# Decoder trunk on eight cores: more raw weight slots, and another order of loads, clears and splits at the start

### What is the reference?

```python
def rms_norm(x, g):
    return x * lax.rsqrt(jnp.mean(x * x, axis=-1, keepdims=True) + EPS) * g
...
    h = jnp.concatenate([meta, x], axis=1)                     # 16 meta tokens + 1024
    u = rms_norm(h, g_mix[i]) @ w_in[i]                        # 1024 -> 2560
    c_b, c_c, c_x, p_in, q, k, v = jnp.split(u, SPLITS, axis=-1)
    y_conv = c_b * causal_dwconv(c_c * c_x, w_conv[i])
    y_pool = multiscale_pool(p_in, w_pool[i], pool_scale[i])
    y_attn = stick_breaking_attention(to_heads(q), to_heads(k), to_heads(v))
    h = h + jnp.concatenate([y_conv, y_pool, y_attn], axis=-1) @ w_out[i]
    m = rms_norm(h, g_mlp[i]) @ w_up[i]                        # 1024 -> 4096
    h = h + jnp.square(jax.nn.relu(m)) @ w_down[i]
return rms_norm(h, g_final)[:, N_META:]
```

### Which lines change?

Four raw slots are added: three in new space and one in a region that is free once the values are done. Chunks up to the queries use 4 slots as before, those of the middle stage use 8 instead of 4, and the late ones 15 instead of 11. The eight columns of norm weights all travel in `head`, and `vec` is loaded last of the opening loads. SyncE waits for `head` to land before it issues the load of the second channel block of x and what follows. GpSimd clears `q_hi` and `q_lo` only after the first low split of the value weights. ScalarE's split of chunk 6 waits for all low parts of x. VectorE splits the first pool chunk before it copies `r_row` out of PSUM instead of after.

```diff
--- before.py
+++ after.py
@@ -67,7 +67,7 @@
 
 HEAD_X = 272
 HEAD_G = BANK + HEAD_X
-HEAD_W = HEAD_G + 8
+HEAD_W = HEAD_G + D // P
 ROW_RING = 4
 ROW_OWN, ROW_META, ROWS = NB, NB + 1, NB + 2
 
@@ -100,7 +100,6 @@
     KF = region(2 * 352 * 4)
     RING = region(3 * 2 * CW * 4)
     RAW = region(4 * CW * 4)
-    CONST = region(0)
     HI_LO = 2 * CW * 4
     RING_B = 3
     RING_C = 7
@@ -178,10 +177,11 @@
     raw = [at(f"raw{i}", [P, CW], F32, RAW + i * 4096) for i in range(4)]
     raw += [at(f"raw{i}", [P, CW], F32, KR + (i - 4) * 4096) for i in range(4, 7)]
     raw += [at(f"raw{i}", [P, CW], F32, KR + 2 * KHALF + (i - 7) * 4096) for i in range(7, 11)]
+    EXTRA = region(3 * CW * 4)
+    raw += [at(f"raw{i}", [P, CW], F32, EXTRA + (i - 11) * 4096) for i in range(11, 14)]
+    raw += [at("raw14", [P, CW], F32, AR + 28672)]
     ring_deep = ring_c + [ring_b[n % RING_B] for n in range(OUT_AT, DEEP_AT)]
     RING_DEEP = len(ring_deep)
-
-    cursor[0] = CONST
 
     def const(name, shape, dt):
         n = 1
@@ -208,10 +208,13 @@
 
     H_SPLITS = range(MLP_AT, MLP_AT + 6)
     RAW_AT = DEEP_AT + 1
-    RAW_DEEP = (4, 5, 6, 0, 7, 8, 9, 10, 1, 2, 3)
+    RAW_RING = (11, 12, 13, 14, 0, 1, 2, 3)
+    RAW_DEEP = (4, 5, 6, 11, 12, 13, 14, 0, 1, 2, 7, 8, 9, 10, 3)
 
     def raw_slot(n):
-        return n % 4 if n < RAW_AT else RAW_DEEP[(n - RAW_AT) % len(RAW_DEEP)]
+        if n < POOL_AT:
+            return n % 4
+        return RAW_RING[(n - POOL_AT) % len(RAW_RING)] if n < RAW_AT else RAW_DEEP[(n - RAW_AT) % len(RAW_DEEP)]
 
     def raw_before(n):
         return max((i for i in range(n) if raw_slot(i) == raw_slot(n)), default=None)
@@ -244,7 +247,7 @@
         return head[:, ATTN:ATTN + w] if i == 0 else x_raw[:, k, c0:c0 + w]
 
     def x_gain(k):
-        return head[:, HEAD_G:HEAD_G + 1] if k == 0 else vec[:, G_MIX + k:G_MIX + k + 1]
+        return head[:, HEAD_G + k:HEAD_G + k + 1]
 
 
     TILES = [(7, 6, 5), (4,), (3,), (2,), (1,), (0,), (-1,)]
@@ -395,7 +398,9 @@
                     sp_eng.wait_ge(wv_lo_done, 2 * before + 2)
                 elif before is not None:
                     sp_eng.wait_ge(lo_done, split_rank(before))
-                elif raw_slot(n) >= 4:
+                elif raw_slot(n) == 14:
+                    sp_eng.wait_ge(v_ready, NB + 1)
+                elif 4 <= raw_slot(n) < 11:
                     sp_eng.wait_ge(z_ready, NT if raw_slot(n) < 7 else SLOTS)
                 sp_eng.dma_start(raw[raw_slot(n)][:], w_all[n]).then_inc(raw_loaded[raw_slot(n)], 16)
 
@@ -413,12 +418,13 @@
             for i in range(1, FIRST):
                 load_x(i)
             sp_eng.dma_start(raw[0][:, ATTN:CW], w_all[0, :, ATTN:CW]).then_inc(raw_loaded[0], 16)
+            sp_eng.wait_ge(head_loaded, 16)
             load_x(FIRST)
-            sp_eng.dma_start(vec[:], vecs).then_inc(vec_loaded, 16)
             for j in range(1, V_CHUNKS):
                 load_chunk(j)
                 load_x(FIRST + 2 * j - 1)
                 load_x(FIRST + 2 * j)
+            sp_eng.dma_start(vec[:], vecs).then_inc(vec_loaded, 16)
             sp_eng.wait_ge(consts_made, 1)
             for g in range(len(WINDOWS)):
                 r = (g % 2) * HD
@@ -464,6 +470,7 @@
 
             nc.gpsimd.affine_select(out=neg_f[:], in_=neg_f[:], compare_op=ALU.is_gt, fill=0.0, base=1,
                                     pattern=[[-1, P]], channel_multiplier=1).then_inc(consts_made, 1)
+            pool.wait_ge(wv_lo_done, 1)
             for q in (q_hi, q_lo):
                 nc.gpsimd.memset(q[:].bitcast(F32), 0.0).then_inc(consts_made, 1)
             def split_k(u):
@@ -541,8 +548,6 @@
                     act.wait_ge(raw_loaded[raw_slot(k // 2)], loaded(k // 2))
                 if k >= 1:
                     nc.scalar.activation(wv_hi[:, k, :], value_raw(k), ACT.Copy).then_inc(wv_hi_done, 1)
-                if k == 1:
-                    act.wait_ge(vec_loaded, 16)
                 for i, (kk, c0, w) in enumerate(X_PARTS):
                     if kk != k:
                         continue
@@ -556,6 +561,7 @@
             act.wait_ge(ms_ready, 1)
             nc.scalar.activation(r_tok[:], r_tok[:], ACT.Sqrt).then_inc(sd_ready, 1)
             split_hi(5)
+            act.wait_ge(x_lo_done, len(X_PARTS))
             split_hi(6)
             act.wait_ge(r_tok_made, 1)
             act.wait_ge(sq_made, ROWS)
@@ -726,8 +732,6 @@
                     dve.wait_ge(wv_first_made, 1)
                 else:
                     dve.wait_ge(wv_hi_done, k)
-                if k == 1:
-                    dve.wait_ge(vec_loaded, 16)
                 nc.vector.tensor_tensor(wv_lo[:, k, :], value_raw(k), wv_hi[:, k, :].bitcast(F32), ALU.subtract).then_inc(wv_lo_done, 1)
                 for i, (kk, c0, w) in enumerate(X_PARTS):
                     if kk != k:
@@ -748,6 +752,7 @@
             dve.wait_ge(consts_made, 8)
             nc.vector.tensor_copy(neg_tri[:], neg_f[:]).then_inc(tri_made, 1)
             nc.vector.memset(ones_bf[:], 1.0).then_inc(pad_made, 1)
+            dve.wait_ge(vec_loaded, 16)
             for i, column in enumerate((PAD0, PADM)):
                 nc.vector.tensor_scalar(pad_bf[:, i, :], ident_bf[:], vec[:, column:column + 1], None, ALU.mult).then_inc(pad_made, 1)
 
@@ -778,10 +783,11 @@
             dve.wait_ge(v_meta_made, 1)
             nc.vector.tensor_tensor(v_meta[0:N_META, :], v_meta[0:N_META, :], psum[0:N_META, 2, :], ALU.add).then_inc(v_meta_made, 1)
             split_lo(Q_AT + 3)
+            split_lo(POOL_AT)
             for i, (bank, c0, w) in enumerate(ROW_CUTS):
                 dve.wait_ge(row_ready, 1)
                 nc.vector.tensor_copy(r_row[:, c0:c0 + w], psum[:, bank, 0:w]).then_inc(r_ready, 1)
-            for n in range(POOL_AT, POOL_AT + RING_B):
+            for n in range(POOL_AT + 1, POOL_AT + RING_B):
                 split_lo(n)
             dve.wait_ge(r_ready, len(ROW_CUTS))
 
@@ -1339,7 +1345,7 @@
         head = np.zeros((P, HEAD_W), np.float32)
         head[:, :ATTN] = w_all[0, :, :ATTN]
         head[:, ATTN:HEAD_G] = xt[:, 0, :HEAD_X]
-        head[:, HEAD_G] = v[:, G_MIX]
+        head[:, HEAD_G:] = v[:, G_MIX:G_MIX + KT]
         in_maps.append({"head": head, "xt": xt,
                         "x_rows": rows, "vecs": v, "w_pool": np.ascontiguousarray(np.asarray(w_pool)[0]),
                         "g_final": np.asarray(g_final), "w_all": w_all})
```

### What did one profiled run look like?

One profiled execution on the slowest core, in us unless ns is written; L12 is line 12 of the kernel. 1 busy time (PEld: TensorE's weight loads), 2 busy tenths in 40 slices (PEclk: granted clock), 3 DMA queues, 4 the chain that ended last, 5 costly groups with the idle time before them and its releaser, 6 DMA issues.

```text
span 287.8 us, 3858 instructions; the slowest of 8 cores (285.8 to 287.8 us)
## 1 busy us (share of the span) xinstructions
PE 272.6 (95%) x1424; PEld 226.0 (79%) x1424; DVE 182.7 (63%) x243; ACT 173.3 (60%) x242; POOL 43.9 (15%) x56
## 2 busy tenths in 40 slices
PE   6799999989999999999999999997999999999981
PEld 2588888669999999999979765775888888888850
DVE  4568315256831343337766945999997798868882
ACT  3476768563122463426747875768869687758762
POOL 6000000110023223222112220008101101011000
PEclk9999999999999999999999999999999999999997
DMA  7999797427402200020427899869999999999911
GB/s 151 296 329 328 273 293 259 148 73 219 149 0 73 75 0 2 0 73 9 137 78 208 286 296 303 297 216 282 335 266 322 347 346 343 323 298 332 332 57 73
DMA packets 17074, 59.18 MB, mean 206 GB/s; under 512 B 2320, under 2 KB 2448, under 8 KB 17056
## 3 DMA queue, kind: packets, MB, share of 16 engines
q1 hardware_dynamic: 17056, 58.94, 64.5%
HBM read 58.41 MB, written 0.52 MB: 205 GB/s over the span
## 4 chain that ended last, share of the span: by engine, by line
PE 77%; DMA 12%; DVE 4%; ACT 3%; POOL 1%; issue 1%; SPq 0%; ACTq 0%; DVEq 0%
PE psum L1092 18%; PE psum L993 14%; PE psum L1231 11%; DMA raw<-w_all 10%; PE psum L1254 7%; PE psum L1121 5%; PE psum L1159 4%; PE psum L1087 3%; PE psum L1135 3%; PE psum L1146 3%; PE psum L1177 2%; DMA x_raw<-xt 2%; PE psum L1015 2%; DVE rc_lo L717 2%; PE psum L1041 1%; POOL m_buf L516 1%
## 5 line engine op out<-in xcount | busy, mean ns | idle before, releaser
L717 DVE TENSOR_TENSOR rc_lo<-raw,rc_hi 128x1024 fp32r<-128x1024 f32 x49 | 58.9, 1240 | 11.6 <-ACT rc_hi L528 11.3
L717 DVE TENSOR_TENSOR rb_lo<-raw,rb_hi 128x1024 fp32r<-128x1024 f32 x39 | 46.9, 1221 | 21.0 <-ACT rb_hi L528 20.4
L528 ACT ACTIVATE rc_hi<-raw 128x1024 fp32r<-128x1024 f32 x49 | 50.1, 1058 | 8.8 <-DMA raw<-w_all 8.8
L1092 PE MATMUL psum<-xt_hl,rb_hi 128*128 128x352 f32 (+2 forms) x224 | 52.0, 318 | 1.3 <-DVE rb_lo L717 1.0
L528 ACT ACTIVATE rb_hi<-raw 128x1024 fp32r<-128x1024 f32 x39 | 40.5, 1056 | 14.6 <-PE psum L1092 10.7
L1092 PEld LDWEIGHTS psum<-xt_hl,rb_hi 128*128 128x128 f32 x224 | 37.9, 188 | 1.9 <-DVE rb_lo L717 1.4
L1092 PE MATMUL psum<-xt_hl,rb_lo 128*128 128x352 f32 (+2 forms) x112 | 35.3, 315 | 0.0
L993 PE MATMUL psum<-wv_hi,xt_hl 128*128 128x512 f32 x112 | 35.1, 393 | 0.1
L516 POOL TENSOR_TENSOR m_buf<-m_buf 128x512 f32<-128x512 f32 x8 | 13.2, 1648 | 85.0 <-ACT m_buf L687 85.0
L993 PEld LDWEIGHTS psum<-wv_hi,xt_hl 128*128 128x128 f32 x112 | 21.1, 188 | 5.2 <-issue 0.5
L993 PE MATMUL psum<-wv_lo,xt_hl 128*128 128x512 f32 x56 | 22.0, 392 | 0.0
(11 more groups left out here) (192 smaller groups left out, 537.8 us busy)
## 6 DMA issues: line engine op xcount, KB each, us to landing
raw<-w_all SPq DMA_DIRECT2D x91, 512.0 KB, 9.1
row<-x_rows SPq DMA_DIRECT2D x9, 512.0 KB, 6.4
x_raw<-xt SPq DMA_DIRECT2D x7, 520.0 KB, 11.8
x_tok<-x_rows SPq DMA_DIRECT2D x1, 512.0 KB, 4.7
g_final_b<-g_final SPq DMA_DIRECT2D x1, 512.0 KB, 9.6
out<-o_buf SPq DMA_DIRECT2D x2, 256.0 KB, 2.6
head<-head SPq DMA_DIRECT2D x1, 396.0 KB, 3.1
x_raw<-xt SPq DMA_DIRECT2D x1, 256.0 KB, 6.5
```

The source lines that it names most:

```text
L528: nc.scalar.activation(parts(n)[0], raw[raw_slot(n)][:], ACT.Copy).then_inc(hi_done, 1)
L717: nc.vector.tensor_tensor(lo, raw[raw_slot(n)][:], hi.bitcast(F32), ALU.subtract).then_inc(lo_done, 1)
L1092: ins = nc.tensor.matmul(dst, w, x, start=(k == 0 and i == 0), stop=(k == KT - 1 and i == len(passes) - 1))
```

### How long did it take before?

| | us |
|---|---|
| timed runs: median (lowest to highest) of 3 | 298.4 (290.48 to 314.28) |
| the profiled execution's own time | 289.5 |
| its span, slowest core | 287.8 |
| TensorE matmul busy | 272.6 (95%) |
| VectorE busy | 182.7 (63%) |
| ScalarE busy | 173.3 (60%) |
| GpSimd busy | 43.9 (15%) |
| HBM traffic | 205 GB/s over the span |

### What happened to the run time?

The kernel now needs 1.0% less time.

The kernel after takes 288.79 us in the median of 17 runs (287.14 to 297.19), the kernel before, timed beside it, 292.99 us (290.48 to 314.28). The ratio of those runs is 0.9896, with a 95% interval of 0.9872 to 0.9921: about 3.0 us faster. The profiled execution of the kernel after took 287.22 us; its slowest core (core 3) has a span of 285.5 us.

A forecast was written before the change was run, and what follows sets the result against it. The prediction took TensorE as the bound, busy 272.6 of 287.8 us. From 289.5 us it took 2.5 + 1.0 + 0.8 = 4.3, giving 285.2, and chose 286 us, 8 in 10 between 283 and 297.

The forecast's parts named there:

- The starting point: Base of the sum: the profiled execution's 289.5 us, with the lowest timed run 1 us higher.
- sum of 4.3 us: All gains together: 2.5 us before the meta matmuls, 1.0 us in the first pool unit, 0.8 us from raw slots.
- the opening: From first weights copy to channel block 1: shorter waits bring TensorE there some 3 us sooner, 2.5 us kept.
- the slots: Late weight chunks: four more chunks loaded in the idle middle cover TensorE's 0.8 + 0.3 us split waits, gaining 0.8 us.
- The cap that the prediction set: Before the meta matmuls: v saves begin at 48.27 us whatever TensorE does, so only 2.5 us are kept.
- The pool unit: First pool unit: splitting before the r_row copies removes TensorE's wait for rb_lo, 1.0 us.
- The 1.9 us wait for m_buf stays: In the MLP: TensorE's 1.9 us wait for m_buf was expected to remain unchanged.

### Why was the prediction wrong in its size?

**What changed the time.** The main cause is the four raw slots. In the kernel before, the arrival of the last weight chunks set the end on five of the eight cores: they took 13.7 to 14.6 us from the last transpose to TensorE's end, against 11.6 us without a wait. (On the other three the granted clock had fallen earlier, as described below; they came to this point at least 1.6 us later for it, and took 11.6 us.) From 220 to 250 us the DMA engines moved 343 GB/s without a gap, that is one chunk of 512 KB (524,288 bytes) in 1.53 us, while TensorE in the MLP takes 8 chunks in 11.4 us, 1.43 us each. TensorE gains on the loads with each chunk, and when the chunks in store are used up it waits. The old slots also kept the store small: between 185 and 195 us, with SyncE waiting for free slots, the DMA engines were busy for 0.70 of the time on the slowest core, against 0.97 with the new slots. The last chunk landed at 274.7 us in the mean of the cores before, at 269.5 us with the slots alone, at 274.3 us with the order changes alone and at 267.6 us with both. With both, TensorE needs 11.6 us from the last transpose to its end on every core.

With the slots alone the mean span of the eight cores fell by 3.6 us over the timed runs, with both parts by 3.8 us, with the order changes alone by 1.9 us. The time is that of the slowest core, and moved less: ratio 0.9931 with the slots alone, 0.9931 with the order changes alone, 0.9896 with both. The sharpest proof is one operation moved. The first squaring of the MLP was given to ScalarE. The kernel before stayed at 0.9994, though TensorE passed the second transpose 2.1 us earlier; the kernel after fell from 0.9896 to 0.9791. So 2 us won near the start of the MLP are lost with the old slots and kept with the new ones. Why the order changes win something with the old slots is not shown.

**The starting point.** The prediction set out from the profiled execution's 289.5 us and a lowest timed run 1 us above it. The median run of the kernel before takes 291.6 us. The prediction's sum of 4.3 us taken from there is 287.3 us; the prediction said 286 us and the measurement 288.45 us. About half of the miss is this step. The other half is the sum, 4.3 us where about 3 us were won, and that sum is nearer than its terms: the opening (2.5 us) was far too high and the slots (0.8 us) far too low.

**The step that failed: the opening, forecast at 2.5 us, won nothing that shows.** The forecast took two waits of the profile before, for the third piece of x and for the norm weights, out of TensorE's time up to channel block 1 of x. That the copy of the first weights would fall from 2.08 to 0.7 us was right in kind (it took 0.43 us), and so was TensorE's earlier start, 5.06 instead of 6.00 us in the mean. But channel block 1 starts at 13.16 us in the mean of the cores in both kernels. The forecast read one core: the slowest core of the profile before reached block 1 at 13.99 us, the latest of the eight, whose others had 12.59 to 13.32 us. And what TensorE wins at the start it now spends waiting for data: on six of the eight cores 0.4 to 2.1 us for the third piece of x, on four of them 0.7 to 2.2 us for x of channel block 1, whose load is issued at 3.98 us instead of 2.65 us; no core waits for neither. The sum took away two waits without asking when the bytes behind them land. With the old opening put back in the kernel after, block 1 started at 13.29 us, and the mean span over three timed runs was 283.2 us, against 284.0 us. With only SyncE's wait for the first transfer taken out of the kernel after, block 1 started at 12.97 us. The cap that the prediction set, the v saves from 48.27 us on, never came into play: it let the meta matmuls start at 50.3 us, and they started at 51.87 us in the mean, 51.93 us before. The opening was not tried alone in the kernel before, where a small gain of it stays possible.

**The pool unit, forecast at 1.0 us, was right.** The forecast took away TensorE's wait for the low half of the first pool chunk. From the first meta matmul to the first pool matmul it is 11.88 us before and 10.71 us after in the mean of the cores, and the 1.0 us wait for rb_lo is gone on all eight. Nearly all of the 1.2 us by which the kernel after is ahead at this point is won here. With the order changes and the old slots the last stretch, from the last transpose to TensorE's end, took 13.1 us, as before.

**The other step that failed: the slots, forecast at 0.8 us, were undersized.** The prediction priced them by the waits of the slowest core, 0.8 + 0.3 us. That is too little even for that core: its last stretch took 13.7 us, 2.1 us more than the 11.6 us without a wait. And two other cores of the kernel before, which got through the start of the MLP some 2 us sooner, took 14.3 and 14.6 us for it: an early core waits longer, and all TensorEs ended within 2 us of each other. What is won ahead of this wait is lost in it, so the worth of the slots is more than the wait as it stood. The slots alone took 3.6 us from the mean span over the timed runs and 0.7% from the time of the slowest core.

**"The 1.9 us wait for m_buf stays" was wrong for the slowest core.** This is TensorE's wait, before its first MLP transpose, for the squaring that GpSimd makes in m_buf. It was 3.1 us there, and behind it the granted clock fell. The chain of the kernel after on its slowest core:

```profile
192.34 5.06 POOL m_buf L523
...
198.10 7.11 PE psum L1237 x24
...
268.69 11.02 PE psum L1260 x48
```

and of the kernel before on its own slowest core:

```profile
194.85 3.90 POOL m_buf L516
...
199.46 5.48 PE psum L1231 x24
...
277.75 3.75 PE psum L1254 x15
```

The 24 matmuls behind the transpose took 7.11 us instead of 5.48 us. At 205 us the slowest core had lost all of its lead of 2.5 us over the slowest core before (205.21 against 204.94 us), and only the last stretch, 11.6 instead of 13.7 us, put TensorE's end 1.8 us ahead. The busy time and the clock in stretches of 2 us, in the columns PE, PEld, DVE, ACT, POOL, granted clock, DMA share and GB/s, show the fall:

```profile
194.00:196.00 2.00, 0.34 (x2) 0.00 (x0) 2.00 (x3) 1.67 (x4) 2.00 (x1) 1.00 1.00 356
196.00:198.00 2.00, 0.55 (x5) 0.56 (x6) 0.49 (x1) 0.00 (x0) 2.00 (x2) 1.00 1.02 358
198.00:200.00 2.00, 2.00 (x8) 1.59 (x8) 0.98 (x2) 1.86 (x3) 0.39 (x1) 0.67 1.00 313
200.00:202.00 2.00, 2.00 (x7) 1.54 (x6) 2.00 (x3) 2.00 (x3) 0.00 (x0) 0.50 1.08 272
202.00:204.00 2.00, 2.00 (x10) 1.66 (x9) 2.00 (x3) 0.52 (x1) 0.00 (x0) 0.97 0.95 203
```

A clock of 0.50 is 1.2 GHz, half of 2.4 GHz. It fell after TensorE had been busy for 0.34 and 0.55 us of two stretches of 2 us. On core 1 of the same execution the wait was 2.0 us, TensorE was busy for 0.36 and 1.68 us of the same stretches, and the clock stayed at 1.00. The length of the wait alone does not decide. Over all profiled executions the clock fell behind 7 of 8 waits of 3.1 us and behind 4 of 22 waits of 1.9 to 2.0 us.

The clock also fell without any wait, at about 100 to 108 us in the attention, on 9 of 64 profiled cores. Core 7 of the kernel after with the squaring on ScalarE:

```profile
100.00:104.00 4.00, 4.00 (x29) 3.98 (x29) 1.35 (x3) 2.93 (x7) 0.57 (x2) 0.71 0.00 0
104.00:108.00 4.00, 4.00 (x15) 4.00 (x15) 1.45 (x4) 0.98 (x3) 1.10 (x2) 0.50 0.00 0
```

and core 1 of the same execution:

```profile
104.00:108.00 4.00, 4.00 (x29) 4.00 (x28) 2.41 (x6) 1.93 (x6) 1.77 (x4) 1.00 0.00 0
```

TensorE counted as busy throughout; core 7 got through 15 matmuls where core 1 got through 29, and took 3.1 us longer from the first pool matmul to the MLP. In all five profiled executions with the new slots the slowest core is one whose clock fell at one of these two places; in the three with the old slots it is not. In the kernel after it was the core with the 3.1 us wait: 285.5 us against 282.4 to 284.9 us. With the first squaring on ScalarE no core had that wait.

**What stays open.** How much each part adds to the slowest core's time is known only roughly, as the intervals are 0.5 to 0.9% wide. The eight slots of the middle stage and the fifteen of the late one were not tried apart, nor were the single order changes other than SyncE's wait. Why the clock falls in the attention on some cores is not known; it did on 8 of 40 cores with the new slots and on 1 of 24 with the old ones, which is too few to say whether the slots have to do with it. Whether the late squaring on all eight cores of the profile after (six of eight before) is due to the change or to chance was not settled either. The squaring was late on four cores with the slots alone, on six with the order changes alone, on two with the old opening in the kernel after and on four without SyncE's wait for the first transfer.

### What carries over to other kernels?

When loads and compute run at nearly the same rate to the end, look at all cores for who waits at the end, and compare bytes per second wanted with bytes per second moved before pricing any saving ahead of it: here 524,288 bytes in 1.43 us, 367 GB/s, were wanted and 343 GB/s moved, and 2 us saved near the start of the MLP were worth nothing with 11 slots and 1% with 15. A gap on the slowest core of one profile is not a gap on all: eight cores gave 13.2 us where the one gave 14.0. And a wait of 2 to 3 us on TensorE in the middle of dense work should be priced with the clock that it may cost: here 1.6 us or more behind 7 of 8 waits of 3.1 us and 4 of 22 waits of 2 us.

### What did the runs show of the hardware?

GpSimd and VectorE hold each other up. The squaring is 128x512 fp32 on GpSimd, from SBUF to SBUF; VectorE runs seven splits of 128x1024 in that time, each 1.22 us long when nothing holds it up. On core 1 of the kernel with the slots alone GpSimd got in after the split that was running, and the next split took 2.06 us:

```profile
194.04 1.63 POOL L521 TENSOR_TENSOR m_buf<-m_buf 128x512 f32<-128x512 f32 x1 [26.51 <-ACT m_buf L692]
```

```profile
194.69 2.06 DVE L722 TENSOR_TENSOR rc_lo<-raw,rc_hi 128x1024 fp32r<-128x1024 f32 x1
```

On core 1 of the kernel after two more splits went first, at their usual length, and the one after them took 2.06 us:

```profile
192.35 3.92 POOL m_buf L523
```

```profile
193.01 1.22 DVE L723 TENSOR_TENSOR rc_lo<-raw,rc_hi 128x1024 fp32r<-128x1024 f32 x1
```

```profile
195.28 2.06 DVE L723 TENSOR_TENSOR rc_lo<-raw,rc_hi 128x1024 fp32r<-128x1024 f32 x1
```

Most of the later squarings took 1.04 us. On the eight cores of the kernel before the first squaring lasted 1.63 us (two cores), 3.9 us (four) or 5.06 us (two). The steps are whole splits, which follow each other every 1.14 us: beyond the one that was running it waited for none, two or three. Over the 48 cores of the six profiled kernels with this squaring on GpSimd it was none on 18, two on 22 and three on 8, and it always began 0.73 to 0.75 us before the running split ended. So what decides is not seen in these traces, and it differs between the cores of one execution. The same two engines met in the opening: a VectorE copy of 128x512 took 2.08 us beside two clears of GpSimd on the slowest core before (0.48 to 1.93 us on the others), and 0.43 us without them on all eight cores after.

The Trainium skill, page "SBUF — State Buffer", section "SBUF: two separate sides", says that a port pair is shared by the two engines under an exclusive lock, and that whichever starts first holds it for its whole instruction; for a VectorE operation with two SBUF inputs this is said against a GpSimd operation that reads SBUF, which is the case of the split and the squaring. The traces agree in that the loser waits and the winner keeps its time (1.22 us for a split). That a GpSimd operation which is already waiting can still see two or three more VectorE instructions go first is what these traces add.
